# A gated-parallel decoder layer on Trainium2: the last tap of the gate half's width-3 convolution moves from TensorE to VectorE

**Profiler page.** How to read it: one execution, slowest core, us unless ns; L and a number is a source line. 1 busy time by engine, 2 the same in 40 slices (tenths; PEclk the granted TensorE clock), 3 DMA queues, 4 the chain that set the end, 5 groups by cost and what they waited for, 6 DMA issues and landing times.

```text
span 1571.1 us, 27166 instructions; the slowest of 8 cores (1557.2 to 1571.1 us)
## 1 busy us (share of the span) xinstructions
PE 1416.0 (90%) x8209; PEld 715.7 (46%) x8356; DVE 1008.2 (64%) x1587; ACT 662.3 (42%) x1158; POOL 331.1 (21%) x835
## 2 busy tenths in 40 slices
PE   1476999999969899999998699999999899999994
PEld 0132555665534455555553344465544344444441
DVE  1339787886656655654664788888766645554465
ACT  3323676767103423224226456776720443223323
POOL 3124222113211121221221132222121122222120
PEclk9987999999989899999998899999999999999997
DMA  9672655449986233442451485544386425543342
GB/s 170 128 91 46 92 79 92 78 78 145 164 174 156 41 48 48 68 64 35 69 111 14 85 181 92 81 72 78 51 145 150 67 38 74 74 72 47 57 73 107
DMA packets 114411, 138.85 MB, mean 88 GB/s; under 512 B 24016, under 2 KB 65136, under 8 KB 114272
## 3 DMA queue, kind: packets, MB, share of 16 engines
q0 software_dynamic: 74064, 101.43, 44.2%
q1 hardware_dynamic: 40208, 35.67, 8.0%
HBM read 213.96 MB, written 12.32 MB: 144 GB/s over the span
## 4 chain that ended last, share of the span: by engine, by line
PE 79%; DMA 7%; DVE 6%; issue 4%; ACT 2%; POOL 1%; SPq 0%; DVEq 0%; ACTq 0%; POOLq 0%
PE psb L370 32%; PE psb L582 21%; PE psb L602 7%; PE psb L421 4%; PE psb L556 4%; PE psb L514 4%; PE psb L504 3%; DVE GT L827 2%; DMA WB<-w_co 2%; DMA X<-xT 2%; DMA WB<-w_ada 1%; PE psb L395 1%; DMA WPH<-w_ph 1%; DVE STAT L910 1%; ACT SQ L628 1%
## 5 line engine op out<-in xcount | busy, mean ns | idle before, releaser
L582 PE MATMUL psb<-H,WB 128*128 128x512 bf16 (+1 forms) x1885 | 363.3, 349 | 7.8 <-DVE H L836 4.3
L370 PE MATMUL psb<-H,WB 128*128 128x512 bf16 (+1 forms) x1877 | 355.2, 347 | 2.7 <-DVE US L934 0.4
L582 PEld LDWEIGHTS psb<-H,WB 128*128 128x128 bf16 x1920 | 173.5, 98 | 191.7 <-issue 13.3
L370 PEld LDWEIGHTS psb<-H,WB 128*128 128x128 bf16 x1920 | 172.4, 98 | 181.0 <-issue 1.1
L787 ACT ACTIVATE UPB<-psb 128x512 bf16<-128x512 f32 (+1 forms) x240 | 123.2, 532 | 246.1 <-PE psb L582 218.4
L867 DVE SCALAR_TENSOR_TENSOR X<-psb,MOD,X 128x512 f32<-128x512 f32 x224 | 164.7, 749 | 92.2 <-PE psb L370 50.5
L1060 DVE SCALAR_TENSOR_TENSOR GT<-UPB,PV,psb 128x512 f32<-128x512 bf16 (+1 forms) x120 | 79.7, 664 | 189.7 <-PE psb L602 189.7
L370 PE MATMUL psb<-GV,WB 128*128 128x512 bf16 (+1 forms) x783 | 147.8, 347 | 0.9
L799 ACT ACTIVATE FT<-psb,PV 128x512 f32<-128x512 f32 (+1 forms) x120 | 72.7, 623 | 173.9 <-PE psb L602 172.5
L602 PE MATMUL psb<-UPB,DG 128*128 128x512 bf16 (+1 forms) x586 | 119.3, 351 | 2.3 <-POOL UPB L1236 1.6
L1132 POOL DMA_DIRECT2D WB<-w_in x104 | 55.7, 536 | 295.0 <-PE psb L370 102.6
(11 more groups left out here) (138 smaller groups left out, 1768.8 us busy)
## 6 DMA issues: line engine op xcount, KB each, us to landing
WB<-w_in POOLq DMA_DIRECT2D x104, 256.0 KB, 4.7
WB<-w_up POOLq DMA_DIRECT2D x96, 256.0 KB, 4.8
X<-xT SPq DMA_DIRECT2D x48, 256.0 KB, 9.5
WB<-w_ada POOLq DMA_DIRECT2D x48, 256.0 KB, 7.1
WB<-w_dn POOLq DMA_DIRECT2D x96, 128.0 KB, 2.9
yT<-X SPq DMA_DIRECT2D x32, 256.0 KB, 3.5
WB<-w_ro POOLq DMA_DIRECT2D x32, 160.0 KB, 4.7
UP<-US SPq DMA_DIRECT2D x64, 64.0 KB, 3.6
```

Source lines behind the costliest of these rows:

```text
L370: ins = e.matmul(PSB[b][:, 0:ct.cn], lhsT=wt[:, k, :], rhs=rhs(k, ct), start=(k == 0), stop=(k == kc - 1))
L582: ins = e.matmul(PSB[b][:, 0:ct.cn], lhsT=wt[:, k, :], rhs=hr(k, ct), start=(k == 0), stop=(k == 7))
```

**Old kernel.**

- median of 3 runs: 1568.66 us (1568.65 to 1569.05)
- the profiled execution: 1572.7 us
- its span on the slowest core, core 4: 1571.1 us
- spans of the eight cores: 1557.2 to 1571.1 us
- mean granted TensorE clock of the cores: 0.968 to 0.973
- channel mixing of pass 0, core 4: about 514 to 882 us
- channel mixing of pass 1, core 4: about 1235 to 1545 us

**Computes.**

```
h  = _rmsnorm(x, p["g_norm2"]) * (1 + scale2) + shift2
up = h @ p["w_up"]                                    # 1024 -> 2 * 3072
up, new_ffn_buf = _causal_dwconv(ffn_buf, up, p["w_ffn_dw"], p["b_ffn_dw"])   # width 3
g, v = jnp.split(up, 2, axis=-1)
x  = x + gate2 * ((jax.nn.gelu(g) * v) @ p["w_down"])
```

**Patch.**

```diff
--- before.py
+++ after.py
@@ -196,8 +196,8 @@
     off[0] = region
     UPB = alloc("UPB", [128, 4 * GF, 2 + TP + NS * 10], BF16)
     GV = alloc("GV", [128, 2 * GF, NCMAX], BF16)
-    FT = [alloc("FT%d" % i, [128, 512], F32) for i in range(4)]
-    DG3 = alloc("DG3", [128, 2, 5, 128], BF16)
+    FT = [alloc("FT%d" % i, [128, 512], F32) for i in range(6)]
+    DG3 = alloc("DG3", [128, 2, 4, 128], BF16)
     FS = alloc("FS", [128, 48, NS, 2], F32)
     XN = alloc("XN", [128, 8, 512], F32)
     off[0] = region
@@ -263,7 +263,7 @@
         rx_a, rxc_p, conv4_v, gelu_a = sig("rx_a"), sig("rxc_p"), sig("conv4_v"), sig("gelu_a")
         gate_a, root_a, bx_v, hg_v = sig("gate_a"), sig("root_a"), sig("bx_v"), sig("hg_v")
         up_a, upc_p, dg3_v, ffg_a, gv_v = sig("up_a"), sig("upc_p"), sig("dg3_v"), sig("ffg_a"), sig("gv_v")
-        tap_v = sig("tap_v")
+        tap_v, tapg_v = sig("tap_v"), sig("tapg_v")
         csn_p, mgb_a = sig("csn_p"), sig("mgb_a")
 
         def x_ready(w, p, ch, ti, since):
@@ -588,18 +588,18 @@
                         ub = (q % 2) * 2 * GF
                         dk = (q * GF + i) % 2
                         for ct in tiles:
-                            for half, name, freed in ((0, "cg", ffg_a), (1, "cv", tap_v)):
+                            for half, name, freed in ((0, "cg", tapg_v), (1, "cv", tap_v)):
                                 c = 24 * half + q * GF + i
                                 sl = ub + GF * half + i
                                 ev = (name, p, q, i, ct.idx)
-                                taps = 2 if half else 3
+                                taps = 2
                                 b = bank(freed, *((p, q, i, ct.idx)))
                                 counts.bank[ev] = b
                                 w.wait_ge(*dg3_v.at(p, c))
                                 w.wait_ge(*upc_p.at("halo", p, c))
                                 w.wait_ge(*up_a.at("up", p, c, ct.idx))
                                 for tap in range(taps):
-                                    ins = e.matmul(PSB[b][:, 0:ct.cn], lhsT=DG3[:, dk, 3 * half + tap, :], rhs=ct.halo_r(UPB, sl, 2, tap), start=(tap == 0), stop=(tap == taps - 1))
+                                    ins = e.matmul(PSB[b][:, 0:ct.cn], lhsT=DG3[:, dk, 2 * half + tap, :], rhs=ct.halo_r(UPB, sl, 2, tap), start=(tap == 0), stop=(tap == taps - 1))
                                 ins.then_inc(*mm.up(*ev))
                         if p < NPASS - 1 and (q, i) == (NG - 1, GF - 1):
                             rms("n1", p + 1, tiles[1])
@@ -781,22 +781,18 @@
                             w.wait_ge(*mm.at("up", p, c, ct.idx))
                             if q >= 2:
                                 w.wait_ge(*mm.at("cv" if half else "cg", p, q - 2, i, tiles[-1].idx))
-                                if half:
-                                    w.wait_ge(*tap_v.at(p, q - 2, i, tiles[-1].idx))
+                                w.wait_ge(*(tap_v if half else tapg_v).at(p, q - 2, i, tiles[-1].idx))
                                 w.wait_ge(*upc_p.at("out", p, c - 2 * GF))
                             e.activation(out=ct.halo_w(UPB, ub + GF * half + k2, 2), in_=ps(ct, "up", p, c, ct.idx), func=AF.Copy).then_inc(*up_a.up("up", p, c, ct.idx))
                         if p < NPASS - 1 and (q, i) == (NG - 1, GF - 2):
                             rms("n1", p + 1, tiles[0])
                     elif what == "conv":
                         for ct in tiles:
-                            k = ft % 4
+                            k = ft % 6
                             ft += 1
                             counts.bank[("ft", p, q, i, ct.idx)] = k
-                            if ft > 4:
-                                w.wait_ge(*gv_v.at(*counts.bank.get(("ftprev", p, ft - 4), (0, 0, 0, 0))))
-                            counts.bank[("ftprev", p, ft)] = (p, q, i, ct.idx)
-                            w.wait_ge(*mm.at("cg", p, q, i, ct.idx))
-                            e.activation(out=ct.tmp(FT[k]), in_=ps(ct, "cg", p, q, i, ct.idx), func=AF.Gelu_apprx_tanh, bias=pv("bfd", q * GF + i), scale=1.0).then_inc(*ffg_a.up(p, q, i, ct.idx))
+                            w.wait_ge(*tapg_v.at(p, q, i, ct.idx))
+                            e.activation(out=ct.tmp(FT[k]), in_=ct.tmp(FT[k]), func=AF.Gelu_apprx_tanh, bias=pv("bfd", q * GF + i), scale=1.0).then_inc(*ffg_a.up(p, q, i, ct.idx))
                         if p < NPASS - 1 and (q, i) == (NG - 1, GF - 1):
                             rms("n1", p + 1, tiles[1])
                 for ct in tiles if last else tiles[:1]:
@@ -1044,27 +1040,39 @@
                         if n >= 2:
                             pq, pi = divmod(n - 2, GF)
                             w.wait_ge(*mm.at("cv" if half else "cg", p, pq, pi, tiles[-1].idx))
-                        taps = 2 if half else 3
-                        e.tensor_tensor(out=DG3[:, n % 2, 3 * half:3 * half + taps, :], in0=IDB.unsqueeze(1).to_broadcast([128, taps, 128]),
-                                        in1=pv("wfd", c * 3, taps).unsqueeze(2).to_broadcast([128, taps, 128]), op=ALU.mult).then_inc(*dg3_v.up(p, c))
+                        e.tensor_tensor(out=DG3[:, n % 2, 2 * half:2 * half + 2, :], in0=IDB.unsqueeze(1).to_broadcast([128, 2, 128]),
+                                        in1=pv("wfd", c * 3, 2).unsqueeze(2).to_broadcast([128, 2, 128]), op=ALU.mult).then_inc(*dg3_v.up(p, c))
 
                 dg3(0)
                 dg3(1)
+                prev_gv = {}
                 for what, q, i in pairs_plan():
                     gb = (q % 2) * GF
                     if what == "conv":
-                        for ct in tiles:
-                            fa = FT[counts.bank.get(("ft", p, q, i, ct.idx), 0)]
+                        value = []
+                        for ct in tiles:
+                            k = counts.bank.get(("ft", p, q, i, ct.idx), 0)
+                            fa = FT[k]
+                            c = q * GF + i
+                            if (p, k) in prev_gv:
+                                w.wait_ge(*gv_v.at(*prev_gv[(p, k)]))
+                            prev_gv[(p, k)] = (p, q, i, ct.idx)
+                            w.wait_ge(*mm.at("cg", p, q, i, ct.idx))
+                            e.scalar_tensor_tensor(out=ct.tmp(fa), in0=ct.halo_r(UPB, (q % 2) * 2 * GF + i, 2, 2), scalar=pv("wfd", c * 3 + 2), in1=ps(ct, "cg", p, q, i, ct.idx),
+                                                   op0=ALU.mult, op1=ALU.add).then_inc(*tapg_v.up(p, q, i, ct.idx))
                             tb = vt()
+                            value.append((ct, fa, tb))
                             w.wait_ge(*mm.at("cv", p, q, i, ct.idx))
-                            e.scalar_tensor_tensor(out=ct.tmp(tb), in0=ct.halo_r(UPB, (q % 2) * 2 * GF + GF + i, 2, 2), scalar=pv("wfd", (24 + q * GF + i) * 3 + 2), in1=ps(ct, "cv", p, q, i, ct.idx),
+                            e.scalar_tensor_tensor(out=ct.tmp(tb), in0=ct.halo_r(UPB, (q % 2) * 2 * GF + GF + i, 2, 2), scalar=pv("wfd", (24 + c) * 3 + 2), in1=ps(ct, "cv", p, q, i, ct.idx),
                                                    op0=ALU.mult, op1=ALU.add).then_inc(*tap_v.up(p, q, i, ct.idx))
+                        for ct, fa, tb in value:
                             w.wait_ge(*tap_v.at(p, q, i, ct.idx))
                             w.wait_ge(*ffg_a.at(p, q, i, ct.idx))
                             if q >= 2:
                                 w.wait_ge(*mm.at("dn", p, q - 2, 7, tiles[-1].idx))
-                            e.scalar_tensor_tensor(out=ct.flat(GV, gb + i), in0=ct.tmp(tb), scalar=pv("bfd", 24 + q * GF + i), in1=ct.tmp(fa),
+                            e.scalar_tensor_tensor(out=ct.flat(GV, gb + i), in0=ct.tmp(tb), scalar=pv("bfd", 24 + c), in1=ct.tmp(fa),
                                                    op0=ALU.add, op1=ALU.mult).then_inc(*gv_v.up(p, q, i, ct.idx))
+                        w.wait_ge(*gv_v.at(p, q, i, tiles[-1].idx))
                         if q * GF + i + 2 < NG * GF:
                             dg3(q * GF + i + 2)
                     elif what == "down" and q < NG - 1:
@@ -1074,6 +1082,7 @@
                                     resid(p, ct, 5, f, ("dn", p, q, f, ct.idx), lambda: x_ready(w, p, f, ct.idx, "n2"))
                                 else:
                                     resid(p, ct, 5, f, ("dn", p, q, f, ct.idx), lambda: w.wait_ge(*x_v.at("dn", p, q - 1, f, ct.idx)))
+                        w.wait_ge(*x_v.at("dn", p, q, 7, tiles[-1].idx))
 
                 def final_chunk(ct, ch, rs):
                     x_ready(w, p, ch, ct.idx, "nf")
```

**After the run.** The edit saved 0.6% of the run time.

The changed kernel takes 1560.49 us (median), the one before, measured beside it, 1568.98. The ratio of the two is 0.994, 95% interval 0.9918 to 0.9961, which is 9.4 us less (6.1 to 12.9); it leaves out the slower executions, in which the cores of a die ran at a lower clock and which the medians contain. Measured again (the run change_again) it was 0.9928 (0.9909 to 0.9947), 11.3 us less. The forecast was 12.7 us less, 1556.0 us.

What follows compares the result with a forecast made beforehand. PE was taken to bound the channel mixing. Savings of -20.4 us, plus 3.9 and 2.2 at the ends and 1.6 for the clock, gave -12.7 us: 1556.0 us from 1568.66, range 1552 to 1561.5.

Steps and rivals of the forecast that it cites:

- What bounds it: Channel mixing of both passes: PE is the bound, busy 270.27 of 272 and 215.90 of 217 us.
- -10.9 us for 22 units of pass 0: Pass 0 convolutions: three matmuls fewer on PE save 0.496 us in each of 22 counted units.
- -9.5 us for 22 units of pass 1: Pass 1 convolutions: two matmuls fewer on PE save 0.432 us in each of 22 counted units.
- Inner units cost nothing: Inner units: VectorE's added taps stay hidden under PE's 9.8 us, its unit some 6.5 us; cost 0.
- Buffers, banks, ScalarE's copies: Inner units: banks free in time; first copy slips 0.2 us, 1.5 behind a down sweep; nobody waits.
- End of pass 0, +3.9: Last two convolutions of pass 0: squares start 9.27 us after their start instead of 5.34, costing 3.9 us.
- End of pass 1, +2.2: Last two convolutions of pass 1: PE goes on at 8.54 us instead of 6.34, costing 2.2 us.
- The clock, +1.6: Last wait of pass 1: PE empty 4.3 us, clock falls, next matmuls slower by 1.6 us, bounds 0 to 2.8.
- the clock stays up: Rival for the last wait of pass 1: no clock fall, -14.3 us in all, 1554.4 us; chance 0.20.
- the ends are not hidden: Rival claimed both ends' waits are hidden, so all 48 convolutions count: -22.3 us, 1546.4 us; chance 0.07.
- The slower one: Rival: VectorE falls behind a down sweep, PE waits for banks; 6 us more lag gives 1589 us; chance 0.05.
- the hand-over rival: Inner units: PE-VectorE-ScalarE hand-over costs PE 0.1 us in each of 46 units, +4.6, 1560.6 us; chance 0.12.

Runs made afterwards that it cites:

- change_again: The changed kernel unaltered, measured a second time beside the kernel before; ratio to before 0.9928.
- value_two_taps: Changed kernel with one more value-half tap moved from PE to VectorE, leaving one value matmul a tile; ratio to the kernel before 0.9824.
- both_two_taps: Changed kernel with two taps of both the gate and value halves on VectorE, one matmul a tile each; ratio to the kernel before 0.9761.
- three_ft: Changed kernel with FT in three buffers instead of six; ratio to the kernel before 0.9929.
- pass1_only: The change in pass 1 alone, with pass 0 as in the kernel before; ratio to the kernel before 0.9973.
- last_as_before: Changed kernel with the last convolution of each pass (unit 23) as in the kernel before; ratio to the kernel before 0.9897.
- two_taps_last: Changed kernel with two value-half taps on VectorE and the last convolution of each pass as in the kernel before; ratio to the kernel before 0.9755.

**Why the prediction was right, and what missed in it.**

- **What bounds it**: right. PE is busy in over 99% of both inner stretches before and in all of them after, and the time follows its matmuls.
- **-10.9 us for 22 units of pass 0**: measured 9.21 + 0.65 = 9.9 (and 10.2 in the second trace). A unit gave 9.21 / 19 = 0.485 us, not 0.496, so the matmul of 128 columns was mis-sized, 0.053 instead of 0.064 (its price is not fixed: the further taps took a unit from 9.78 to 9.28 and 8.78, 0.50 each). The larger part is missing between conv 19 and 22, and it goes with the clock. On the cores whose mean granted clock there was 1.00 the stretch took 52.25 us before and 50.78 in change_again, 1.47 less, which is three units in full. But four cores of eight kept the 1.00 before, none with the change and two in change_again; all others took longer, up to 54.6 before and 53.2 with the change. Why fewer cores kept it was not tried and stays open.
- **-9.5 us for 22 units of pass 1**: measured 9.50.
- **Inner units cost nothing**: right; value_two_taps and both_two_taps show how much room there was. VectorE's unit is 5.7 us (658.85 to 664.54), not the 6.5 reckoned.
- **Buffers, banks, ScalarE's copies**: right, no wait of PE.
- **End of pass 0, +3.9**: the first sum of squares is later by 3.74 us, the mechanism as counted. The term was mis-sized all the same, the sweep is 4.3 us later: behind the empty PE the eight sums run at a clock of 0.50 on all eight cores, and from the first of them to the sweep it is 5.26 us instead of 4.6 to 4.9. The prediction named this as a possibility and left it out of the sum.
- **End of pass 1, +2.2**: measured 8.45 - 6.34 = 2.1. The wait is 3.84 us, not 4.3 (the prediction's own terms, 8.54 less 4.1, give 4.4): the matmul before it ends at 4.61 in the profile, by its modelled end and after a wait of 0.18 within the sweep.
- **The clock, +1.6**: it fell on all eight cores in each of the four traces of this wait (the change twice, three_ft, and pass1_only with 3.90 us), 37 matmuls taking 9.42 to 11.03 us instead of 8.18. The rival "the clock stays up" falls for this wait. The term was mis-sized: the run that kept PE busy gave 2.2 back, and the later start cost 1.5 at the end where 2.2 was forecast, so that 3.7 for both terms against a forecast of 3.8 is two errors that cancel. With the rule quoted there from the Trainium skill, "TensorE: Matmul & The Clock Gate", section "HAM oscillation — how this bites in real kernels", the traces agree at 3.84 us; at 2.13 us, in last_as_before, six cores of eight kept their clock.
- **The other rivals** fall too: the ends are not hidden, no inner unit waits for a hand-over, and VectorE did not fall behind, not even with twice the taps. The slower one asked for VectorE to need over half as long again in a unit as the 6.5 us I reckoned; both_two_taps came to 8.78, a third more, and PE did not wait. Beyond that it was not tried.
- **The sum**: -12.7 forecast, -11.3 by the stages, -9.4 and -11.3 by the two timings. The missing 1.4 are the 1.0 of pass 0's units and the 0.4 of its end. The time alone would not have decided: 1560.49 us lies closer to the 1560.6 of the hand-over rival than to the 1556.0 forecast. It is the stages and the absence of waits in the inner units that exclude that rival.

**What to carry to other kernels.**

Work that leaves an engine which is busy all the time is gained in full as long as the engine that takes it is not slower for each unit, and it may be full. (This is one kernel; a unit that is longer on the taking engine was not tried.) The price is paid where the stage ends, in the last unit or two, where nothing is behind which the longer chain could hide, and TensorE, waiting there, can lose its clock as well: make the old split there. Here that took the 11 us of the change to 18, and with more taps moved the 41 to 59.

**What the runs showed of the hardware that I had not expected.**

How long PE may stand empty before its clock falls is no fixed length. In the same place, the wait of the last sweep, 1.46 us cooled none of eight cores, 2.13 us two of eight in one kernel and six of eight in another, 2.88 us five, 3.84 us all. The six of eight (two_taps_last) had another wait of 1.50 us and one matmul ahead of the 2.13, here on core 1; the two of eight (last_as_before) had none, and there cores differ within one kernel:

```profile
1485.74 0.38 PE L425 MATMUL psb<-GV,WB 128*128 128x512 bf16 x1 [1.50 <-DVE GV L1072]
1488.25 9.86 PE L425 MATMUL psb<-GV,WB 128*128 128x512 bf16 x37 [2.13 <-DVE GV L1072]
```

The earlier trace rows show a wait of 3.54 us elsewhere behind which the clock had stayed up.

The gelu takes 0.722 us for 512 columns from SBUF in place, where it took 0.687 from PSUM. Behind the bar of each row stand its busy us and the mean of one gelu in ns, of the kernel before and of the change:

```profile
L799 ACT ACTIVATE FT<-psb,PV 128x512 f32<-128x512 f32 x96 | 65.6, 687 | 173.7 <-PE psb L602 172.3 <-DVE GV L1066 0.4
L795 ACT ACTIVATE FT<-FT,PV 128x512 f32<-128x512 f32 x96 | 69.0, 722 | 221.1 <-DVE FT L1061 221.1
```

The Trainium skill, "VectorE: DVE Perf Modes", section "The TRN2 errata — SBUF-src ops pay a fixed extra latency per instruction", gives ScalarE 224 cycles for an SBUF source and 172 for PSUM at 1.2 GHz, which would be an estimate of 43 ns; the traces have 722 - 687 = 35.
